# Two ticks a slot in the experts' plan, a smaller share for VectorE, new weights of the string, scaling on ScalarE, and 1 KB packets

## The chip, the cores and the metric

The kernel runs on one core of one Trainium2 chip. The metric is device time in microseconds (us); lower is better. TensorE, VectorE, ScalarE, GpSimd and SyncE each run their own instructions in program order and meet at semaphores.

## The reference

A hybrid diffusion backbone with two layers, 256 context tokens and 256 latent tokens, D = 1024, all float32. Each layer normalises, projects once (4096 gate columns included), runs four token mixers (latent attention, grouped attention with rotary, bidirectional mLSTM, Hyena convolution), merges them with sigmoid gates, and then adds PEER experts:

```python
def peer(h, wq, subkeys, u_tab, v_tab):
    q = (h @ wq).reshape(T, PEER_HEADS, 2, PEER_DK // 2)
    s = jnp.einsum('thcd,hcnd->thcn', q, subkeys)
    sv, si = lax.top_k(s, PEER_TOPK)                    # 16 of 128, twice
    cand = sv[:, :, 0, :, None] + sv[:, :, 1, None, :]  # 256 pairs
    best, pos = lax.top_k(cand, PEER_TOPK)
    ...
    act = jax.nn.gelu(jnp.einsum('thkd,td->thk', u_tab[ib], hb))
    return jnp.einsum('thk,thkd->td', (gb * act), v_tab[ib])
```

With 8 heads and 16 experts a head, each token needs 128 rows of `peer_u` and 128 of `peer_v`, 4 KB a row. Layer 0 does this for context and latent tokens (four tiles of 128 tokens), layer 1 for the latent tokens (two tiles).

## The kernel before

The program is five stages: `begin`; `alone` (the mixers of layer 0's context, and the modulations); `experts_beside` (layer 0's experts, with the latent tokens' mixers and the start of layer 1 beside them); `alone` (the latent tokens' mixers of layer 1); `experts` (its experts); `store`.

A stage is a plan: a list of (part, tick) pairs written out by hand-set places. `perform` walks the list once for each engine and calls `part.tensor(pe, i)`, `part.vector(dve, i)` and so on, so the list is the program order of every engine at once. A wait in one tick holds back all later ticks of that engine.

`Peer` is the experts' part. Its unit is the slot `n`. In each slot GpSimd issues one indirect gather of 128 `peer_u` rows (512 KB, into a ring of 5, `u_rows`) and one of `peer_v` rows (ring of 5, `v_rows`) for the expert 20 slots behind (`LV`). VectorE computes one dot (L1847, 128x1024). The weighted sum over the v rows is made in PSUM by TensorE: ScalarE builds a diagonal matrix from a coefficient (L1807), and TensorE multiplies it with the row tile (L1744; a product is four MATMUL records). For some slots, `on_dve`, VectorE does this sum instead (L1871, `out_rows += coef * v_rows`). In the first two tiles these are one in three (`v % 128 % 3 == 2`, from 8 on), 80 in all; in every run of `Peer` also ten of the last twenty.

Every 16 slots is a window: the query weights `wq` (two loads of 512 KB, L1656, packets of 512 bytes), their products (L1714, 32 MATMUL records, in every second group of eight windows), scores, and a top-k choice spread over eleven ticks of VectorE (`choose`). When `n` passes a multiple of 128, `h_rows` is made anew: TensorE turns h, ScalarE copies it out (L1799), and the next dot waits.

In `experts_beside`, a slot of `Peer` was one tick. The mixers form a string, placed by `weighed` from slot -20 to slot 222: each tick moves on by its share of the string's total `COST`. A second string (layer 1's context) goes from 284 to 460. The string's parts and ticks: Norm 6, Projection 24, Heads 32, Attention 53, Mlstm 69, Hyena 18, Gates 34 with Branches 33, Merged 9, Norm 6. `among` sorts all of it into one list.

`Attention` and `Mlstm` are chains of 16 units, one unit every three ticks (`EVERY`), each step on another engine: scores on TensorE (L828), maximum on VectorE, exponential on ScalarE, reciprocal and scaling on VectorE (L880), transposes on TensorE (L834), copy on ScalarE (L862), sum on TensorE (L842). In `alone`, attention is braided with Hyena and a few ticks of Gates.

## Time and profile before

| | |
|---|---|
| median of 3 runs | 3684.04 us (3683.51 to 3684.91) |
| the profiled execution | 3673.32 us, its span 3671.5 us, so 1.8 us lie around the span |
| busy | TensorE 2924.2 us (80%), VectorE 1986.2 (54%), GpSimd 1753.5 (48%), ScalarE 823.2 (22%) |
| granted TensorE clock, mean | 0.926 |
| moved | 1020.57 MB, 278 GB/s in the mean |
| u gathers and v gathers | 768 each |
| first gather and last dot | 601.8 and 3616.4 us |

A busy share is a mean over stages with different limits. TensorE's time of a MATMUL is modelled and includes its latency, so back-to-back matmuls overlap; the busy us of a stretch count overlapping time once. A clock of 1.00 is 2.4 GHz, the other level is 1.2 GHz. The DMA share is the busy share of 16 engines. The stretches below begin and end where the matmuls of a part of the string do: Projection to 711, Heads to 808, attention to 891, mLSTM to 1023, Hyena to 1106, Gates, Branches and Merged to 1443 us.

### The profile page before, as it was taken

To read this page: it belongs to the slowest core of one execution; us is meant where nothing else is said; L and a number is where in the kernel's file an instruction comes from. 1 tells how busy PE (TensorE), PEld (TensorE's weight loads), DVE (VectorE), ACT (ScalarE), POOL (GpSimd) and SP (SyncE) were. 2 spreads that over 40 slices of the span, in tenths; PEclk is the share of its full clock that TensorE was granted. 3 is DMA by queue.
4 is the path that set the end of the run, shared out by engine and by line. 5 is a ranking of instruction groups with operands and counts; after the bars stand their busy time and mean duration, and the time that the engine had idled before them with its cause. 6 is when DMAs were issued, how large, how long until landed. Compare 5 with 4: busy or idle time off the path is not lost. (4 is left out here: it accounts for less than half of the span.)

```text
span 3671.5 us, 32539 instructions
## 1 busy us (share of the span) xinstructions
PE 2924.2 (80%) x10351; PEld 1710.3 (47%) x10351; DVE 1986.2 (54%) x4972; ACT 823.2 (22%) x1889; POOL 1753.5 (48%) x1580
## 2 busy tenths in 40 slices
PE   5987897879967998677987777697899588777776
PEld 3655676635534665333542232275667334322222
DVE  1213344687684677765566676414334555556653
ACT  1023312124212221112222222112331122222121
POOL 0110001555375567776777777600000377777775
PEclk8998999989888999888999999999999799999998
DMA  7764125978599999998999999843222599999997
GB/s 269 241 228 147 64 87 166 350 269 273 185 344 341 342 384 368 366 367 324 386 372 345 363 352 379 318 123 105 69 69 69 197 380 381 364 359 366 371 363 275
DMA packets 417153, 1020.57 MB, mean 278 GB/s; under 512 B 30674, under 2 KB 199898, under 8 KB 416346
## 3 DMA queue, kind: packets, MB, share of 16 engines
q0 software_dynamic: 232064, 847.35, 62.2%
q1 hardware_dynamic: 184874, 171.15, 14.6%
q8 instruction: 85, 1.39, 0.2%
q14 instruction: 82, 0.67, 0.1%
q10 hardware_dynamic: 48, 0.01, 0.0%
HBM read 1015.25 MB, written 3.15 MB: 277 GB/s over the span
## 5 line engine op out<-in xcount | busy, mean ns | idle before, releaser
L1744 PE MATMUL ps<-v_rows,diag 128*128 128x512 f32 x2672 | 1367.8, 643 | 424.5 <-DMA v_rows<-in_peer_v,chosen 386.9
L1676 POOL DMA_INDIRECT u_rows<-in_peer_u,chosen x768 | 842.1, 1096 | 1268.9 <-DVE chosen L1954 814.9
L1847 DVE CUSTOM_DVE_ANT_0 u_rows<-u_rows,h_rows 128x1024 f32<-128x1024 f32 x768 | 933.9, 1220 | 513.0 <-DMA u_rows<-in_peer_u,chosen 429.8
L1683 POOL DMA_INDIRECT v_rows<-in_peer_v,chosen x768 | 882.5, 1149 | 353.8 <-issue 185.2
L1744 PEld LDWEIGHTS ps<-v_rows,diag 128*128 128x128 f32 x2672 | 495.9, 200 | 1150.4 <-DMA v_rows<-in_peer_v,chosen 697.4
L1447 PE MATMUL ps<-arena 128*128 128x256 f32 x1536 | 371.2, 397 | 32.4 <-DMA arena<-in_w_in 32.2
L1807 ACT ACTIVATE diag<-squares,coef 128x128 f32<-128x128 f32 x668 | 246.5, 397 | 653.1 <-PE ps L1744 363.9
L1447 PEld LDWEIGHTS ps<-arena 128*128 128x128 f32 x1536 | 303.9, 201 | 100.7 <-issue 47.8
L563 PE MATMUL ps<-arena 128*128 128x256 f32 (+1 forms) x896 | 217.1, 402 | 38.9 <-DMA arena<-in_w_in 21.6
L563 PEld LDWEIGHTS ps<-arena 128*128 128x128 f32 (+1 forms) x896 | 173.0, 196 | 84.9 <-issue 34.8
L1714 PE MATMUL ps<-h,wq 128*128 128x256 f32 x768 | 191.5, 399 | 24.7 <-ACT h L433 13.4
L1871 DVE SCALAR_TENSOR_TENSOR out_rows<-v_rows,coef,out_rows 128x1024 f32<-128x1024 f32 x96 | 123.4, 1285 | 119.0 <-DMA v_rows<-in_peer_v,chosen 113.1
L1714 PEld LDWEIGHTS ps<-h,wq 128*128 128x128 f32 x768 | 152.7, 201 | 72.5 <-issue 40.6
L360 POOL DMA_DIRECT2D arena<-in_ada_w x40 | 28.8, 719 | 271.2 <-PE ps L382 231.2
L1508 PE MATMUL ps<-arena 128*128 128x256 f32 x384 | 103.4, 408 | 23.3 <-DMA arena<-in_w_branch 22.4
L1775 ACT COPY subkeysT<-ps 128x256 f32<-128x256 f32 x48 | 17.9, 372 | 426.1 <-PE ps L1723 312.9
L594 DVE COPY arena<-ps 128x256 f32<-128x256 f32 (+2 forms) x28 | 11.8, 422 | 165.8 <-PE ps L563 143.2
L1508 PEld LDWEIGHTS ps<-arena 128*128 128x128 f32 x384 | 74.9, 204 | 49.5 <-issue 37.8
L1574 PE MATMUL ps<-arena 128*128 128x256 f32 x384 | 87.6, 389 | 5.9 <-DVE arena L1532 5.2
L766 DVE RECIPROCAL arena<-arena 96x512 f32<-96x512 f32 (+2 forms) x21 | 63.9, 3043 | 43.2 <-ACT arena L682 43.0
L382 PE MATMUL ps<-arena,cond 128*32 128x256 f32 x640 | 48.7, 427 | 45.4 <-DMA arena<-in_ada_w 45.4
L1574 PEld LDWEIGHTS ps<-arena 128*128 128x128 f32 x384 | 74.6, 195 | 20.6 <-DVE arena L1532 6.4
(290 smaller groups left out, 2795.1 us busy)
## 6 DMA issues: line engine op xcount, KB each, us to landing
arena<-in_w_in SPq DMA_DIRECT2D x78, 1024.0 KB, 5.2
arena<-in_ada_w POOLq DMA_DIRECT2D x40, 1024.0 KB, 6.4
wq<-in_peer_wq SPq DMA_DIRECT2D x48, 512.0 KB
arena<-in_w_branch SPq DMA_DIRECT2D x24, 512.0 KB, 3.8
arena<-in_w_out SPq DMA_DIRECT2D x12, 1024.0 KB, 5.8
u_rows<-in_peer_u,chosen POOLq DMA_INDIRECT x768
v_rows<-in_peer_v,chosen POOLq DMA_INDIRECT x768
ada_w<-in_ada_w SPq DMA_DIRECT2D x4, 2048.0 KB, 14.1
```

The source lines that it names most:

```text
L563: ins = nc.tensor.matmul(m.ps[0:n, bank, 0:T], w, h[:, k, :], start=(k == 0), stop=(k == KD - 1))
L766: self.own.link(nc.vector.reciprocal(self.tile(x.rs2, j), self.tile(x.rs2, j)))
L1447: ins = nc.tensor.matmul(m.ps[:, self.banks[i % 2], 0:T], self.ring[:, (c + self.flip) % 2, k, (i % 2) * P:(i % 2 + 1) * P], self.f.h[:, k ...
L1508: ins = nc.tensor.matmul(m.ps[:, self.banks[n % 2], 0:T], self.wb[:, n // 4 % 2, a, (k % 4) * P:(k % 4 + 1) * P], self.f.yT[:, i, a, :], s ...
L1574: ins = nc.tensor.matmul(m.ps[:, self.banks[k % 2], 0:T], self.ring[:, c % 2, j, (k % 2) * P:(k % 2 + 1) * P], self.acc[:, j, :], start=(j ...
L1676: nc.gpsimd.indirect_dma_start(x.us[:, n % self.RU, :], None, self.u_rows, bass.IndirectOffsetOnAxis(x.chosen[:, w, q:q + 1], 0)).then_inc ...
L1683: nc.gpsimd.indirect_dma_start(x.vs[:, v % self.RV, :], None, self.v_rows, bass.IndirectOffsetOnAxis(x.chosen[:, w, q:q + 1], 0)).then_inc ...
L1714: ins = nc.tensor.matmul(m.ps[:, self.QB, c * T:(c + 1) * T], x.wq[:, c, k, :], self.h[:, k, :], start=(k == 0), stop=(k == KD - 1))
L1744: ins = nc.tensor.matmul(m.ps[:, half, :], x.dg[:, (self.nth[v] - 1) % self.DIAG, :], x.vs[:, v % self.RV, half * BANK:(half + 1) * BANK], ...
L1807: nc.scalar.activation(x.dg[:, k % self.DIAG, :], m.sq[:, C_ID, :], ACT.Copy, scale=x.co[:, c:c + 1]).then_inc(self.diag_done, 1)
L1847: nc.vector.tensor_tensor_reduce(u, u, x.ht, 1.0, 0.0, ALU.mult, ALU.add, x.dots[:, at:at + 1]).then_inc(self.u_dotted, 1)
L1871: nc.vector.scalar_tensor_tensor(out=x.ob, in0=x.vs[:, v % self.RV, :], scalar=x.co[:, c:c + 1], in1=x.ob, op0=ALU.mult, op1=ALU.add).then ...
```

## The change

- `Peer` has two ticks a slot. The even one holds the weights' loads, the u gather, scores and query products, ScalarE's copies and diagonals, and the dot; the odd one the v gather, the v product, the sums' copy and VectorE's choice, coefficients and additions. The strings are placed in doubled ticks, so they can fall between the two.
- VectorE's share: `v % 3 == 2` only where the string's tick at that slot is Projection, Hyena, Gates, Branches or Merged, and from 14 to 126 in a tile.
- `COST` changes, and the second string starts at slot 290.
- `Attention`'s scaling moves from VectorE to ScalarE, as a step of its own; a unit has nine steps, and the steps behind it come a tick later. This holds in all three places where attention runs.
- `wq` is loaded as half of the rows with 256 columns (packets of 1 KB), not all rows with 128 columns. The products of the two column halves go into two banks, the second of which the transposes use too; keys are turned at -27, results at 155 and 157 (before: -23, 149 and 151).

The core of the diff:

```diff
-        self.ticks = self.EVERY * (self.n - 1) + 8
-        (self.scored, self.maxed, self.exped, self.normed, self.turned, self.turn_out, self.summed, self.y_out
-         ) = sems("scored", "maxed", "exped", "normed", "turned", "turn_out", "summed", "y_out")
+        self.ticks = self.EVERY * (self.n - 1) + 9
...
-            if s == 4:
+            if s == 5:
...
-            if s == 6:
+            if s == 7:
...
-            if s == 5:
+            if s == 4:
+                act.wait_ge(self.inverted, u + 1)
+                nc.scalar.activation(x.pr[:, u % 2, 0:n], x.pr[:, u % 2, 0:n], ACT.Copy, scale=x.st[:, 1, u:u + 1]
+                                     ).then_inc(self.normed, 1)
+            if s == 6:
...
-            if s == 7:
+            if s == 8:
...
-                self.own.link(nc.vector.reciprocal(x.st[:, 1, u:u + 1], x.st[:, 1, u:u + 1]))
-                nc.vector.tensor_scalar(x.pr[:, u % 2, 0:n], x.pr[:, u % 2, 0:n], x.st[:, 1, u:u + 1], None, ALU.mult
-                                        ).then_inc(self.normed, 1)
+                nc.vector.reciprocal(x.st[:, 1, u:u + 1], x.st[:, 1, u:u + 1]).then_inc(self.inverted, 1)
...
-        self.ticks = HEAD + self.n + 28
-        self.on_dve = [v % 128 % 3 == 2 and v % 128 >= 8 if v < 128 * aided else
-                       v >= self.n - self.LV and v % 2 == 0 for v in range(self.n)]
-        self.nth = [self.on_dve[:v + 1].count(self.on_dve[v]) for v in range(self.n)]
+        self.ticks = 2 * (HEAD + self.n + 34)
+        self.share([])
...
+        if i % 2 == 0:
+            self.ask_weights(sp, i // 2 - HEAD)
+
+    def ask_weights(self, sp, n):
+        d, l, x = self.d, self.l, self.x
...
-                at = self.head(w) * T + c * P
-                sp.dma_start(x.wq[:, c, :, :], d["peer_wq"][l].rearrange("(k p) n -> p k n", p=P)[:, :, at:at + P]
-                             ).then_inc(self.wq_in[c], 16)
+                at = self.head(w) * T
+                sp.dma_start(x.wq[:, c, :, :], d["peer_wq"][l].rearrange("(k p) n -> p k n", p=P)[
+                    :, 4 * c:4 * c + 4, at:at + T]).then_inc(self.wq_in[c], 16)
+
+    def share(self, slots):
+
+
+        late = [v for v in range(self.n - self.LV, self.n) if v % 2 == 0]
+        chosen = set(late) | {v for v in slots if 14 <= v % 128 < 127}
+        self.on_dve = [v in chosen for v in range(self.n)]
+        self.nth = [self.on_dve[:v + 1].count(self.on_dve[v]) for v in range(self.n)]
...
+        if i == 0:
+            self.enter(pool)
+        if i % 2 == 0:
+            self.ask_u(pool, i // 2 - HEAD)
+        else:
+            self.ask_v(pool, i // 2 - HEAD)
...
+        if self.turned_queries:
+            pe.wait_ge(self.q_out, self.turned_queries)
...
+        if i % 2 == 0:
+            self.ask_scores(pe, i // 2 - HEAD)
+        else:
+            self.add_v(pe, i // 2 - HEAD)
...
+        w = self.window(n, -27)
         if w is not None:
...
+        for part in range(2):
+            for c in range(2):
+                w = self.window(n, -26 + 2 * part + c)
+                if w is None or self.tile(w) % 2:
+                    continue
+                p, s = w // 16, 8 * (w // 16) + self.head(w)
+                if part == 0 and c == 0:
+                    pe.wait_ge(self.wq_in[0], 16 * (s + 1))
+                    if self.head(w) == 0:
+                        pe.wait_ge(self.normed[p].normed, KD)
+                    if w >= 1:
+                        pe.wait_ge(self.s_out, w)
+                if part == 0 and c == 1:
+                    self.free_turns(pe)
+                if part == 1 and c == 0:
+                    pe.wait_ge(self.wq_in[1], 16 * (s + 1))
+                for k in range(4):
+                    ins = nc.tensor.matmul(m.ps[:, self.QB + c, 0:T], x.wq[:, part, k, c * P:(c + 1) * P],
+                                           self.h[:, 4 * part + k, :], start=(part == 0 and k == 0),
+                                           stop=(part == 1 and k == 3))
+                if c == 1:
+                    ins.then_inc(self.q_mult, 1)
+                    self.turned_queries = s + 1
...
-        for half, at in ((0, 149), (1, 151)):
...
+        for half, at in ((0, 155), (1, 157)):
...
+        if i % 2 == 0:
+            self.copy_scores(act, i // 2 - HEAD)
+        else:
+            self.copy_sums(act, i // 2 - HEAD)
...
+        w = self.window(n, -26)
         if w is not None:
...
+        if i % 2 == 0:
+            self.dot(dve, i // 2 - HEAD)
+        else:
+            self.next_choice(dve, i // 2 - HEAD)
...
-    x.wq, x.sk, x.skT = sb("wq", [P, 2, KD, P]), sb("subkeys", [P, 2, P]), sb("subkeysT", [P, 2, P])
+    x.wq, x.sk, x.skT = sb("wq", [P, 2, KD // 2, T]), sb("subkeys", [P, 2, P]), sb("subkeysT", [P, 2, P])
...
-COST = {Norm: 2.0, Projection: 3.8, Heads: 1.6, Attention: 0.8, Mlstm: 0.8, Hyena: 3.3, Gates: 3.8, Branches: 1.0,
-        Merged: 3.8, Filters: 2.0}
+COST = {Norm: 2.0, Projection: 3.5, Heads: 1.8, Attention: 1.1, Mlstm: 1.1, Hyena: 3.3, Gates: 3.3, Branches: 1.0,
+        Merged: 3.3, Filters: 2.0}
...
-        peer = Peer(nc, sems, m, mod, d, l, [0, CTX], h2, x, (2, 3), [], 2)
+        peer = Peer(nc, sems, m, mod, d, l, [0, CTX], h2, x, (2, 3), [])
...
-        first = weighed(string, HEAD - 20, HEAD + 222, cost)
+        first = weighed(string, 2 * (HEAD - 20), 2 * (HEAD + 222), cost)
+        products = (Projection, Hyena, Gates, Branches, Merged)
+        beside = lambda n: type(max((a for a in first if a[0] <= n), key=lambda a: a[0], default=first[0])[1][0])
+        peer.share([v for v in range(256) if v % 3 == 2 and beside(2 * (HEAD + v + peer.LV)) in products])
...
-        second = weighed(whole(norm_n) + whole(proj_n) + whole(heads_n) + whole(filt), HEAD + 284, HEAD + 460, cost)
+        second = weighed(whole(norm_n) + whole(proj_n) + whole(heads_n) + whole(filt), 2 * (HEAD + 290),
+                         2 * (HEAD + 460), cost)
```

## Rows read from the trace of the kernel before

**Rows 1.** Windows: us, engines' busy us (instructions), granted clock, DMA share, GB/s.

```profile
554.00:711.00 157.00, 136.78 (x589) 109.64 (x590) 74.98 (x214) 31.46 (x82) 44.61 (x43) 0.93 0.73 246
711.00:808.00 97.00, 65.43 (x168) 30.58 (x166) 87.37 (x157) 28.30 (x57) 54.71 (x50) 0.86 0.85 294
808.00:891.00 83.00, 76.18 (x323) 43.70 (x324) 63.92 (x164) 33.60 (x85) 41.84 (x40) 0.97 0.79 265
891.00:1023.00 132.00, 120.30 (x493) 69.49 (x493) 94.75 (x297) 41.97 (x95) 56.06 (x51) 0.87 0.66 216
1023.00:1106.00 83.00, 57.16 (x150) 30.08 (x149) 73.25 (x167) 14.03 (x32) 62.96 (x54) 0.85 0.96 353
1106.00:1443.00 337.00, 293.22 (x1069) 204.97 (x1068) 212.86 (x520) 69.87 (x147) 211.15 (x182) 0.93 0.97 359
...
2895.00:3662.00 767.00, 558.11 (x1284) 230.44 (x1284) 449.30 (x1138) 145.99 (x350) 559.94 (x507) 0.94 0.97 359
```

**Rows 2.** The same windows, instructions on u_rows; VectorE's are the dots.

```profile
711.00:808.00 97.00, 27.83 (x23) 28.80 (x25) 0.86 0.85 294
808.00:891.00 83.00, 23.98 (x20) 22.14 (x20) 0.97 0.79 265
891.00:1023.00 132.00, 30.69 (x26) 30.85 (x26) 0.87 0.66 216
...
1106.00:1443.00 337.00, 109.51 (x91) 107.83 (x91) 0.93 0.97 359
```

**Rows 3.** The same windows, instructions on v_rows: TensorE, its loads, VectorE, GpSimd.

```profile
711.00:808.00 97.00, 35.66 (x68) 13.58 (x66) 10.28 (x8) 25.91 (x25) 0.86 0.85 294
808.00:891.00 83.00, 25.53 (x52) 9.84 (x52) 7.68 (x6) 19.70 (x20) 0.97 0.79 265
891.00:1023.00 132.00, 40.16 (x71) 15.27 (x72) 11.51 (x9) 25.21 (x25) 0.87 0.66 216
...
1106.00:1443.00 337.00, 117.86 (x251) 46.48 (x250) 34.10 (x27) 103.32 (x91) 0.93 0.97 359
```

**Rows 4.** Timeline of TensorE beside attention: start, us, instructions.

```profile
837.16 1.88 PE L1744 MATMUL ps<-v_rows,diag 128*128 128x512 f32 x4
838.97 1.09 PE L842 MATMUL ps<-arena,vm 128*64 128x128 f32 x8
839.99 1.12 PE L828 MATMUL ps<-km,arena 96*128 96x512 f32 x2
```

**Rows 5.** TensorE's waits, 711 to 808: us, times, longest.

```profile
PE ps L736 <- DVE arena L768: 20.4, 6, 5.5
```

**Rows 6.** TensorE's waits, 1106 to 1443.

```profile
PE ps L1447 <- DMA arena<-in_w_in: 19.9, 4, 11.6
PE ps L1508 <- DMA arena<-in_w_branch: 13.3, 1, 13.3
```

**Rows 7.** The first windows again, instructions on wq.

```profile
808.00:891.00 83.00, 9.80 (x41) 7.44 (x42) 0.97 0.79 265
891.00:1023.00 132.00, 14.87 (x56) 11.13 (x55) 0.87 0.66 216
```

**Rows 8.** The page's costliest groups, VectorE's additions.

```profile
L1871 DVE SCALAR_TENSOR_TENSOR out_rows<-v_rows,coef,out_rows 128x1024 f32<-128x1024 f32 x96 | 123.4, 1285 | 119.0 <-DMA v_rows<-in_peer_v,chosen 113.1
```

**Rows 9.** Windows of `alone`: attention, then mLSTM.

```profile
2574.00:2678.00 104.00, 91.32 (x427) 65.96 (x425) 39.78 (x97) 36.61 (x84) 0.00 (x0) 0.93 0.18 60
2678.00:2805.00 127.00, 117.52 (x576) 83.55 (x577) 53.80 (x197) 42.47 (x81) 0.00 (x0) 0.94 0.17 55
```

**Rows 10.** TensorE's waits, 2574 to 2678.

```profile
PE ps L842 <- ACT arena L862: 7.4, 11, 0.7
```

**Rows 11.** Groups of ScalarE, 2574 to 2678: busy us, mean ns, idle before.

```profile
L862 ACT COPY arena<-ps 128x512 f32<-128x512 f32 x16 | 9.3, 583 | 41.5 <-PE ps L834 41.5
```

**Rows 12.** Weights' DMA queue, 2900 to 3100: packets, MB, share.

```profile
q1 hardware_dynamic: 9672, 4.85, 8.6%
```

**Rows 13.** The same, 2350 to 2870.

```profile
q1 hardware_dynamic: 38896, 40.83, 25.0%
```

More of the change, by code:

```diff
@@ L816, in hop @@
     def hop(self, i):
-        return [(u, i - self.EVERY * u) for u in range(self.n) if 0 <= i - self.EVERY * u <= 7]
+        return [(u, i - self.EVERY * u) for u in range(self.n) if 0 <= i - self.EVERY * u <= 8]
     def tensor(self, pe, i):
@@ L1695, in tensor, with ask_scores @@
     def tensor(self, pe, i):
[L1696 to L1697 removed]
         if i == 0:
             self.enter(pe)
[L1700 to L1718 removed]
+        if i % 2 == 0:
+            self.ask_scores(pe, i // 2 - HEAD)
+        else:
+            self.add_v(pe, i // 2 - HEAD)
+    def ask_scores(self, pe, n):
+        nc, m, x = self.nc, self.m, self.x
+        ident = m.sq[:, C_ID, :]
+        w = self.window(n, -27)
         if w is not None:
@@ L1735, in tensor, with add_v @@
             ins.then_inc(self.s_mult, 1)
+        for half, at in ((0, -2), (1, 0)):
+            t, r = divmod(n - at, 128)
+            if r == 0 and 0 <= t < self.n // 128:
+                self.free_turns(pe)
+                pe.wait_ge(self.normed[t // 2].normed, KD)
+                for k in range(4):
+                    ins = nc.tensor.transpose(m.ps[:, self.TB, k * P:(k + 1) * P],
+                                              self.h[:, 4 * half + k, (t % 2) * P:(t % 2 + 1) * P], ident)
+                ins.then_inc(self.h_turned, 1)
+                self.turned_rows += 1
+        for half, at in ((0, 155), (1, 157)):
+            t, r = divmod(n - at, 128)
+            if r == 0 and 0 <= t < self.n // 128:
+                self.free_turns(pe)
+                pe.wait_ge(self.o_copied, t + 1)
+                for k in range(4):
+                    ins = nc.tensor.transpose(m.ps[:, self.TB, k * P:(k + 1) * P],
+                                              x.ob[:, (4 * half + k) * P:(4 * half + k + 1) * P], ident)
+                ins.then_inc(self.o_turned, 1)
+                self.turned_out += 1
+    def add_v(self, pe, n):
+        nc, m, x = self.nc, self.m, self.x
         v = n - self.LV + 1
@@ L1775, in scalar @@
             nc.scalar.copy(x.skT.rearrange("p c n -> p (c n)"), m.ps[:, self.TB, 0:2 * P]).then_inc(self.sk_out, 1)
+        w = self.window(n, -22)
+        if w is not None:
             if self.tile(w) % 2 == 0:
@@ L1826, in vector, with dot, next_choice @@
     def vector(self, dve, i):
-        nc, m, x, n = self.nc, self.m, self.x, i - HEAD
+        if i % 2 == 0:
+            self.dot(dve, i // 2 - HEAD)
+        else:
+            self.next_choice(dve, i // 2 - HEAD)
+    def dot(self, dve, n):
+        nc, m, x = self.nc, self.m, self.x
+        if 0 <= n < self.n:
+            if n % 128 == 0:
+                dve.wait_ge(self.h_out, 2 * (n // 128 + 1))
+            g = n // 16
+            if n % 16 == 0 and g >= 4:
+                dve.wait_ge(self.gelu_done, g - 3)
+            dve.wait_ge(self.u_in[n % self.RU], 16 * (n // self.RU + 1))
+            u, at = x.us[:, n % self.RU, :], 16 * (g % 4) + n % 16
+            nc.vector.tensor_tensor_reduce(u, u, x.ht, 1.0, 0.0, ALU.mult, ALU.add, x.dots[:, at:at + 1]
+                                           ).then_inc(self.u_dotted, 1)
+        for half, at in ((0, 156), (1, 158)):
+            t, r = divmod(n - at, 128)
+            if r == 0 and 0 <= t < self.n // 128:
+                dve.wait_ge(self.o_turned, 2 * t + half + 1)
+                lo, kind = self.passes[t // 2] + (t % 2) * P, self.kind[t // 2]
+                for k in range(4):
+                    kk = 4 * half + k
+                    ins = nc.vector.scalar_tensor_tensor(
+                        out=m.resid[:, kk, lo:lo + P], in0=m.ps[:, self.TB, k * P:(k + 1) * P],
+                        scalar=self.mod[:, 5 * KD + kk, kind:kind + 1], in1=m.resid[:, kk, lo:lo + P], op0=ALU.mult,
+                        op1=ALU.add)
+                ins.then_inc(self.o_added, 1)
+    def next_choice(self, dve, n):
+        nc, m, x = self.nc, self.m, self.x
         w = self.window(n, -19)
@@ L1838, in vector @@
             nc.vector.tensor_scalar(x.share[:, w % 4, :], x.ex, x.dn, None, ALU.mult).then_inc(self.shared, 1)
-        if 0 <= n < self.n:
-            if n % 128 == 0:
-                dve.wait_ge(self.h_out, 2 * (n // 128 + 1))
-            g = n // 16
-            if n % 16 == 0 and g >= 4:
-                dve.wait_ge(self.gelu_done, g - 3)
-            dve.wait_ge(self.u_in[n % self.RU], 16 * (n // self.RU + 1))
-            u, at = x.us[:, n % self.RU, :], 16 * (g % 4) + n % 16
-            nc.vector.tensor_tensor_reduce(u, u, x.ht, 1.0, 0.0, ALU.mult, ALU.add, x.dots[:, at:at + 1]
-                                           ).then_inc(self.u_dotted, 1)
         if n % 16 == 1 and 17 <= n <= self.n + 1:
@@ L1878, in vector @@
                                     ).then_inc(self.o_copied, 1)
-        for half, at in ((0, 150), (1, 152)):
-            t, r = divmod(n - at, 128)
-            if r == 0 and 0 <= t < self.n // 128:
-                dve.wait_ge(self.o_turned, 2 * t + half + 1)
-                lo, kind = self.passes[t // 2] + (t % 2) * P, self.kind[t // 2]
-                for k in range(4):
-                    kk = 4 * half + k
-                    ins = nc.vector.scalar_tensor_tensor(
-                        out=m.resid[:, kk, lo:lo + P], in0=m.ps[:, self.TB, k * P:(k + 1) * P],
-                        scalar=self.mod[:, 5 * KD + kk, kind:kind + 1], in1=m.resid[:, kk, lo:lo + P], op0=ALU.mult,
-                        op1=ALU.add)
-                ins.then_inc(self.o_added, 1)
     def choose(self, dve, w):
```

62 lines of the change are left out of this document (13 added, 49 removed).

## The prediction

> **What bounds the kernel now.** I read the busy slices first: the DMA digits are 9 almost everywhere in both expert stages, but 7 and 8 in the first third of `experts_beside`. Then I cut that stage into stretches, one for each part of the string [rows 1]. The reader should see two regimes. In the last stage, and from 1023 us on, the DMA share is 0.96 or 0.97: gathers set the pace, and a slot costs 0.97 x 767 / 256 = 2.9 us of DMA [rows 1]. Beside Heads, attention and mLSTM the share is 0.85, 0.79 and 0.66, and the dots show the pace: 23 slots in 97 us, 20 in 83, 26 in 132, so 4.2, 4.2 and 5.1 us a slot [rows 2]. DMA idles there for 15 + 17 + 45 = 77 us. That is what a better placing could win at most, since the bytes stay.
>
> Who holds those stretches? Beside Heads VectorE is busy 87.4 of 97 us, and TensorE waits 20.4 us for its normalised heads [rows 1, 5]. Beside attention and mLSTM it is TensorE: 76.2 of 83 and 120.3 of 132 us [rows 1]. It is no modelled fullness: in the timeline one operation starts as the last lets go (837.16, 838.97, 839.99), a v product taking 1.8 us of issue [rows 4]. So in these two stretches work given to TensorE is paid for. Beside Gates both are near the limit: DMA 0.97, TensorE 293.2 of 337 us busy and waiting 19.9 + 13.3 us for weights [rows 1, 6].
>
> **Where the slots go.** The string's total cost was 6x2.0 + 24x3.8 + 32x1.6 + 53x0.8 + 69x0.8 + 18x3.3 + 34x3.8 + 33x1.0 + 9x3.8 + 6x2.0 = 519.8, over 242 slots. It becomes 535.2 with 3.5, 1.8, 1.1, 1.1, 3.3, 3.3, 3.3 for the changed ones and 54 ticks of attention. Each part's slots are its cost x 242 / total: Heads 23.8 to 26.0, attention 19.7 to 26.9, mLSTM 25.7 to 34.3, Hyena 27.7 to 26.9, Gates to Merged 91.4 to 79.1, Projection ends at slot 23.5 instead of 28. The layout before agrees with the dots counted (23, 20, 26, 91) [rows 2]. So 18 slots move into the three stretches with idle DMA, 12 out of Gates, and 5 out of Projection.
>
> **VectorE's share.** Of 80 additions in the first two tiles 30 stay: v 92 to 125 and 143 to 194. One costs VectorE 1.285 us [rows 8]. As a product it costs TensorE 35.7 / 17 = 2.1 us beside Heads, 25.5 / 13 = 1.96 beside attention, 40.2 / 18 = 2.24 beside mLSTM (four records are one product) [rows 3], and 1.8 at full clock [rows 4]. By the layout 31 of the 50 fall before the end of Merged. The other 19 fall where gathers set the pace, and TensorE carries nearly all products of the last stage in 558 of 767 us [rows 1]: nothing.
>
> **The terms, stretch by stretch** (change of length):
>
> Projection: the slots 23.5 to 28 leave it, with some three products of 1.8 us and 16 `wq` records of 0.24 [rows 7]. TensorE is full there [rows 1]: -7 (0 to -9).
>
> Heads: VectorE 87.4 - 8 x 1.285 + 3 dots of 1.3 = 81. TensorE 65.4 + 9 x 2.1 + 16 records x 0.24 = 88. DMA 0.85 x 97 + 3 x 2.9 = 91. I take 94: -3 (-6 to +5).
>
> Attention: products 13 to 27, `wq` records 41 to 64. TensorE 76.2 + 14 x 1.96 + 23 x 0.24 = 109 busy us [rows 1, 3, 7]; most latencies overlap more when it is full, and it has 7 us idle. I take 107: +24 (+19 to +33). DMA wants only 0.79 x 83 + 7 x 2.9 = 86.
>
> mLSTM: products 18 to 34, `wq` records 56 to 32. TensorE 120.3 + 16 x 2.24 - 24 x 0.27 = 150 at the granted clock of 0.87; at the 0.97 of the attention stretch it is 134 [rows 1, 3, 7]. Idle are 11.7 us now. The bounds are 134 and 161. An idle TensorE was what went before the low clock in the trace, and it will idle less, so I take the middle, 142, and 2 us of idle: +12 (+2 to +29).
>
> Hyena: one slot less, nine additions stay: -1.
>
> Gates to Merged: 12 slots less are 12 x 2.9 = 35 us if DMA sets it. TensorE alone gives only 5 products x 1.9 = 10, if all its 33 us of waiting for weights stay [rows 6]. These waits are DMA queued behind gathers, and the renewal of `h_rows` at slots 126 to 128 no longer follows directly on Gates' first tick (slot 125, now 137.5). So nearer the first: -27 (-10 to -35).
>
> The sum of the string is -7 - 3 + 24 + 12 - 1 - 27 = -2 us: it wins in one place what it pays in the other.
>
> **Scaling on ScalarE.** A scaled copy of 128x512 is not in the trace; the plain copy takes 0.583 us [rows 11], which I take (0.4 to 0.7), against 0.49 on VectorE. ScalarE is busy 36.6 of 104 us in `alone`, so it is covered; without that cover it would be 16 x 0.6 = 9 us in each attention. Behind it in ScalarE's order stands, a tick later, the next unit's exponential, for which TensorE's next scores wait. What changes is TensorE's order: the transposes were followed directly by the sum that needs their copy, and it waited 11 times 0.7 us, 7.4 in all [rows 10]. Now the next unit's scores come between. Part of this turns into waiting for the exponential: -4 over the two `alone` stages (0 to -10).
>
> **Packets.** The queue moved 4.85 MB in 8.6% of 200 us where packets average 501 bytes, 3.55 us a MB, and 40.83 MB in 25.0% of 520 us where they average 1050 bytes, 3.18 us a MB [rows 12, 13]. A load of 0.524 MB saves 0.19 us. Of 48 loads 32 run where gathers set the pace: 6 us, and as the share there is 0.97 and not 1 I take -4 (0 to -9). The Trainium skill (DMA: Bandwidth & Descriptors, Specifications) has 512 bytes as the least transfer for line rate; by that rule this part brings nothing. The trace speaks against it, but with other traffic in both windows.
>
> **Other edits at nothing.** The second bank makes a query product wait for ScalarE's copy of the keys, one slot old: 0, or 8 windows beside the string x 0.7 = 6 us. The two ticks a slot change only what stands ahead of what, by at most a dot or a choice step of some 1 us; results turned at 155 have a slot's distance to all that need them. The second string starts 6 slots later in a stretch that gathers fill.
>
> **Sum.** -2 - 4 - 4 = -10 us. The profiled execution goes from 3673.3 to 3663 us, the median of the runs, 10.7 us higher, from 3684.0 to **3674 us**.
>
> **Rivals.**
> (a) *TensorE pays in full, slower.* Attention takes 116 and mLSTM 161 us (busy us plus today's idle, clock 0.87), and the order in `alone` wins nothing: 33 + 29 - 38 (the other stretches) - 4 = +20, 3704 us. For it: TensorE's 92% and 91% in these two. Against: a product has been filling waits of the chains too. It decides once the two stretches together exceed 215 + 42 = 257 us. Chance 0.27.
> (b) *The chains set the pace, not TensorE.* In `alone` the same 69 ticks of mLSTM take 127 us with no expert work at all [rows 9], so products might slip into gaps: attention 102, mLSTM 134, Gates -35, `alone` -7: -7 - 3 + 19 + 2 - 1 - 35 - 7 - 4 = -36, 3648 us. Against: the gates and branches fill TensorE there too (117.5 of 127). Chance 0.17.
> (c) *Nothing won beside Gates.* The waits for weights stay, the stretch shrinks by 15: +2, 3686 us. Chance 0.22.
> (d) *Packets are no price.* By the rows only if the other traffic made the difference: -6, 3678 us. The rule of the DMA page cited above is this case. Chance 0.08.
> My forecast has 0.26. Faster by more than 0.2% (7.4 us, about what a measurement of this kernel tells from none) are the forecast, (b) and a little of the others: 0.45. Within are (c), (d) and edges: 0.27. Slower: (a) and the far end of (c), 0.28. The range runs from just below (b) to just above (a): 3645 to 3705. The forecast's own is 3662 to 3684.
>
> **What would show it.** Right: between dots 23 and 49, 76, 110 the stretches are near 94, 107 and 144 us; Gates to Merged near 310; DMA share beside attention below 0.85 still, TensorE above 0.93 there; 718 products; the waits of the sum for its copy in `alone` nearly gone; `wq` packets at 3.2 us a MB. Wrong: mLSTM at 155 or more with the clock at 0.87, or Gates above 320 us; or a new wait of TensorE for the keys' copy or of VectorE for `h_rows`.

## The result, and the profile after

The changed kernel takes 3613.04 us (median of 9 runs, 3603.30 to 3630.10) where the kernel before takes 3679.04 (10 runs, 3666.89 to 3684.91): a ratio of 0.9832, 95% interval 0.981 to 0.9853, so 62 us or 1.7% less (the medians alone differ by 66 us; the ratio is taken over interleaved runs). I had forecast 3674, 10 us less, with a range from 3645. The direction was right, the size a sixth of what came, and the result lies outside the range. The profiled executions take 3673.3 and 3612.0 us: 61.3 us is what the stretches must explain.

First the windows of [rows 1], cut at the same places: Projection, Heads, attention, mLSTM, Hyena, Gates to Merged; then the last stage's dots, and mLSTM in `alone` (columns as there).

```profile
550.00:691.00 141.00, 121.14 (x531) 100.03 (x532) 65.94 (x194) 27.18 (x71) 34.43 (x33) 0.92 0.67 230
691.00:789.00 98.00, 88.92 (x251) 45.59 (x249) 80.76 (x155) 33.14 (x73) 60.50 (x55) 0.95 0.92 323
789.00:893.00 104.00, 103.35 (x406) 57.45 (x407) 61.64 (x172) 48.69 (x120) 56.48 (x56) 1.00 0.89 301
893.00:1031.00 138.00, 134.51 (x538) 71.44 (x536) 100.78 (x327) 46.10 (x110) 64.51 (x65) 0.98 0.75 250
1031.00:1117.00 86.00, 58.47 (x160) 29.91 (x160) 73.16 (x176) 15.60 (x36) 66.29 (x56) 0.88 0.96 361
1117.00:1426.00 309.00, 280.04 (x1030) 199.59 (x1031) 185.89 (x454) 61.89 (x132) 175.49 (x158) 0.95 0.97 353
2845.00:3559.00 714.00, 515.93 (x1223) 212.33 (x1221) 434.29 (x1122) 139.13 (x339) 535.27 (x492) 0.97 0.98 370
...
2626.00:2762.00 136.00, 127.01 (x575) 89.89 (x576) 53.84 (x197) 42.24 (x81) 0.00 (x0) 0.86 0.16 51
```

Attention grew from 83 to 104 us and mLSTM from 132 to 138, Gates to Merged fell from 337 to 309. TensorE is busy 103.35 of 104 us beside attention at a granted clock of 1.00: full. The products in these windows, answering to [rows 3] (four records are one):

```profile
550.00:691.00 141.00, 2.04 (x5) 1.11 (x6) 0.00 (x0) 5.91 (x6) 0.92 0.67 230
691.00:789.00 98.00, 56.55 (x116) 22.30 (x115) 0.00 (x0) 29.77 (x28) 0.95 0.92 323
789.00:893.00 104.00, 50.45 (x106) 18.54 (x107) 0.00 (x0) 28.62 (x28) 1.00 0.89 301
893.00:1031.00 138.00, 68.33 (x140) 24.57 (x138) 0.00 (x0) 33.92 (x32) 0.98 0.75 250
```

From the page, answering to [rows 8]: 2872 records are 718 products, and VectorE keeps 46 of 96 additions.

```profile
L1802 PE MATMUL ps<-v_rows,diag 128*128 128x512 f32 x2872 | 1416.7, 621 | 410.6 <-DMA v_rows<-in_peer_v,chosen 339.8
L1941 DVE SCALAR_TENSOR_TENSOR out_rows<-v_rows,coef,out_rows 128x1024 f32<-128x1024 f32 x46 | 59.0, 1283 | 50.6 <-DMA v_rows<-in_peer_v,chosen 50.4
```

Where the time went, in us between the same events of each profiled execution (the start of a part, or a dot of VectorE). A single stretch scatters by some 3 to 4 us between kernels that are the same there. The last stage scatters by 10: it takes 720.9 to 730.4 us in five kernels (before, weights_only, att_order, only_att, att_engine) that do not differ in it. So the table says where to look, and the ratios say whether it is so.

```
                      before weights_only keys_early dot_first att_order  after share_half
attention, 1st alone    91.8         91.8       92.4      92.4      82.5   81.3       83.4
Projection             134.7        121.4      133.5     133.4     132.5  118.7      121.1
Heads                   97.3        103.0       97.9      99.4     100.3   98.0       97.9
attention               82.8         96.7       85.2      85.2      84.0  103.4       86.3
mLSTM                  132.4        133.4      129.9     126.7     136.2  138.9      133.5
Hyena                   83.0         83.8       84.4      81.4      84.8   85.5       84.2
Gates to Merged        336.9        312.9      340.4     333.3     334.2  309.0      314.0
... to dot 256         130.3        128.7      134.6     132.3     132.7  121.7      121.7
dots 256 to 304        141.1        141.3      138.5     140.1     139.3  136.9      141.1
dots 304 to 352        161.0        164.7      149.2     158.8     160.6  151.7      148.4
dots 352 to 511        468.4        471.0      471.6     462.3     467.2  461.1      470.1
attention, 2nd alone   103.8        103.8      103.8     103.8      95.3   98.1       96.4
mLSTM, 2nd alone       173.1        173.3      173.2     173.3     180.0  182.3      173.5
to dot 512              43.4         43.5       39.4      42.4      43.1   36.6       37.8
dots 512 to 767        721.9        726.9      717.2     715.1     720.9  713.9      712.8
```

From before to after, Projection to Merged gave 13.6 us (I had 2), attention in `alone` 10.5 + 5.7 (I had 4), the stretches from Merged to dot 511 29.4 and the last stage with its head 14.8 (I had 4, for packets). Against that mLSTM in `alone`, which I had left as it was, took 9.2 us more. The largest gap lies where I had priced packets alone, and two edits that I had costed at nothing act there.

### The profile page after: what moved, and what is told of

The parts are those of the page before. It is cut to its first block and busy times, and to the rows that moved or that the text cites. A ratio compares the mean times of both kernels' runs of the same rounds, so it can differ in the third digit from the quotient of the medians.

```text
span 3609.4 us, 33041 instructions
## 1 busy us (share of the span) xinstructions
PE 2952.4 (82%) x10551; PEld 1720.4 (48%) x10551; DVE 1910.5 (53%) x4874; ACT 852.8 (24%) x1982; POOL 1714.3 (47%) x1580
## 5 line engine op out<-in xcount | busy, mean ns | idle before, releaser
L1802 PE MATMUL ps<-v_rows,diag 128*128 128x512 f32 x2872 | 1416.7, 621 | 410.6 <-DMA v_rows<-in_peer_v,chosen 339.8
L1695 POOL DMA_INDIRECT u_rows<-in_peer_u,chosen x768 | 827.4, 1077 | 1208.3 <-DVE chosen L2012 804.5
L1802 PEld LDWEIGHTS ps<-v_rows,diag 128*128 128x128 f32 x2872 | 512.6, 193 | 1153.3 <-DMA v_rows<-in_peer_v,chosen 659.0
L1705 POOL DMA_INDIRECT v_rows<-in_peer_v,chosen x768 | 857.9, 1117 | 386.1 <-PE ps L1802 189.3
L1853 ACT ACTIVATE diag<-squares,coef 128x128 f32<-128x128 f32 x718 | 260.7, 396 | 547.9 <-PE ps L1802 233.4
L1755 PE MATMUL ps<-h,wq 128*128 128x256 f32 x768 | 183.8, 386 | 13.3 <-ACT h L433 13.0
L1941 DVE SCALAR_TENSOR_TENSOR out_rows<-v_rows,coef,out_rows 128x1024 f32<-128x1024 f32 x46 | 59.0, 1283 | 50.6 <-DMA v_rows<-in_peer_v,chosen 50.4
```

Of the source, the lines that this page charges most:

```text
L1695: nc.gpsimd.indirect_dma_start(x.us[:, n % self.RU, :], None, self.u_rows, bass.IndirectOffsetOnAxis(x.chosen[:, w, q:q + 1], 0)).then_inc ...
L1705: nc.gpsimd.indirect_dma_start(x.vs[:, v % self.RV, :], None, self.v_rows, bass.IndirectOffsetOnAxis(x.chosen[:, w, q:q + 1], 0)).then_inc ...
L1755: ins = nc.tensor.matmul(m.ps[:, self.QB + c, 0:T], x.wq[:, part, k, c * P:(c + 1) * P], self.h[:, 4 * part + k, :], start=(part == 0 and ...
L1802: ins = nc.tensor.matmul(m.ps[:, half, :], x.dg[:, (self.nth[v] - 1) % self.DIAG, :], x.vs[:, v % self.RV, half * BANK:(half + 1) * BANK], ...
L1853: nc.scalar.activation(x.dg[:, k % self.DIAG, :], m.sq[:, C_ID, :], ACT.Copy, scale=x.co[:, c:c + 1]).then_inc(self.diag_done, 1)
L1941: nc.vector.scalar_tensor_tensor(out=x.ob, in0=x.vs[:, v % self.RV, :], scalar=x.co[:, c:c + 1], in1=x.ob, op0=ALU.mult, op1=ALU.add).then ...
```

## The experiments

Ratios are to the kernel before, over interleaved runs of both on one chip, with 95% intervals. The runs stand in five groups, each on its own chip, so two ratios of different groups are compared with both intervals in mind. Two kernels are told apart here only by some 0.3 to 0.4%, 10 to 13 us.

### One part alone

**ticks_only**: before with the two ticks a slot, and with the order within a slot that comes with them.

> The kernel before with one part of the change: two ticks a slot, the strings placed in doubled ticks; the share of VectorE (from 14 on in a tile), the weights, the scaling, the packets and the start at 284 are the old ones. Theory A (the finer order is worth something by itself, above all where gathers set the pace and in the last stage): 20 to 40 us faster than before. Theory B (the order inside a slot is worth nothing; the gain beyond my sum comes from the query weights' new load, order and banks): within 7 us of before. My prediction had 0 for this part.

0.9957 (0.9935 to 0.9979): a gain of 0.43%, 16 us, where I had nothing. It lies between theory B (within 7 us) and theory A (20 to 40).

**only_att**: before with attention's part of the diff.

> The kernel before with the scaling of attention on ScalarE alone. My sum: 4 us faster (0 to 10), none of it in the expert stages. If it is over 12 us faster, this part was mis-sized and not only in alone.

0.9976 (0.9962 to 0.9990), 9 us. The two attentions in `alone` take 82.4 and 94.7 us for 91.8 and 103.8, so the stretches win 18 us and the kernel half of it.

**only_wq**: before with the query weights' part: k-halves with 1 KB packets, two banks, keys turned at -27, results at 155 and 157, VectorE's additions from 14 on in a tile, second string from 290.

> The kernel before with the query weights' part alone (1 KB packets, two banks, keys turned at -27, results at 155 and 157, VectorE's share from 14 on, second string from 290). Packets alone: 3 to 9 us faster. If the order and the later start matter too (the stall around the second string's first projection, the head of the last stage): 15 to 30 us faster.

0.9978 (0.9958 to 0.9999), 8 us, the size expected of packets alone. But the gain lies in one stretch: dots 304 to 352 take 148.7 us for 161.0.

**weights_only**: before with the new `COST`.

```
-COST = {Norm: 2.0, Projection: 3.8, Heads: 1.6, Attention: 0.8, Mlstm: 0.8, Hyena: 3.3, Gates: 3.8, ..., Merged: 3.8
+COST = {Norm: 2.0, Projection: 3.5, Heads: 1.8, Attention: 1.1, Mlstm: 1.1, Hyena: 3.3, Gates: 3.3, ..., Merged: 3.3
```

> The kernel before with only the string's new weights: one tick a slot, old share of VectorE, old packets and order, scaling on VectorE. The same weights with the other parts were worth 22 to 28 us (the changed kernel with old share and old weights 3637 us, with old share and new weights 3609). Theory C (the gain stands by itself: idle DMA beside attention and mLSTM is filled and slots leave Gates): 3656 to 3664 us, ratio 0.993 to 0.995; Projection near 121, attention near 100, Gates to Merged near 310 us. Rival G (it needs the other parts: TensorE was the limit beside attention as my sum had it): 3675 to 3690 us.

0.9942 (0.9919 to 0.9964), 3661 us, as theory C had it: the largest single part. From Projection to Merged it wins 15.9 us, more than the whole change does there (13.6). Beside attention it gives back 14 us, not 24, beside mLSTM 1.

### One part undone

**all_but_ticks**: before with everything but the two ticks and the new share of VectorE.

> The kernel before with the new weights of the string, the scaling on ScalarE, the 1 KB packets with their banks and turns, and the start at 290, but one tick a slot and the old share of VectorE (from 14 on). Theory A: 20 to 35 us faster, about half of the change. Theory B: 45 us faster or more, nearly the whole change.

0.9821 (0.9793 to 0.9849), 66 us: theory B, nearly the whole change. So the two ticks and the new share together bring nothing that can be seen once the other parts are in.

**old_share**: the changed kernel, the share set back to every third addition.

> The changed kernel with VectorE's old share of one in three in both first tiles (from 14 on). My sum priced the 50 products that TensorE got at some 35 us of the string's time (attention and mLSTM TensorE-bound): then this kernel is 15 to 35 us faster than the changed one. If VectorE's additions delay the chains as much as the products fill TensorE, it is within 7 us of it. If additions cost more, it is slower.

0.9804 (0.9776 to 0.9833): if anything 0.3% faster than the changed kernel, not resolved, and less than the 15 us that my sum asked for at least. Against all_but_ticks, from which it differs by the two ticks alone, it is 6 us faster with 10 us either side: in this company the ticks' gain is not resolved. By stretch the old share wins 5.8 us beside attention and 5.0 beside mLSTM and loses 6.8 beside Heads (104.8).

**old_cost**: old_share with the old weights too.

> The changed kernel with VectorE's old share (from 14 on) and the old weights of the string; two ticks, scaling on ScalarE, packets and the start at 290 stay. It stands against old_share. Theory C (the weights are the large part: 18 slots moved into stretches where DMA idled are worth up to 2.9 us each when VectorE's share stays): 20 to 40 us slower than old_share. My sum, which had TensorE give it all back: within 7 us of it.

0.9863 (0.9839 to 0.9887): theory C. Against old_share the weights are worth 0.6%, as they are alone.

**old_att**: the changed kernel, attention as before.

> The changed kernel with the scaling of attention back on VectorE. By my sum 4 us slower (0 to 10); over 12 us slower if the later transposes matter beside the experts too.

0.9899 (0.9870 to 0.9928): attention's part is worth 0.67% in this company, 0.24% alone; the intervals leave room for 0.4% in both. More than 12 us was my sign that the later transposes matter beside the experts too, but attention there is hardly shorter than in the changed kernel (102.2 us for 103.4), so the rest is not explained.

**old_wq**: the changed kernel, the query weights' part set back.

> The changed kernel with the old load of the query weights (512-byte packets), one bank, keys turned at -23 and results at 149 and 151. Theory A: 3 to 9 us slower than the changed kernel (packets alone, 4 by my sum). Theory B: 20 us slower or more, half of it in the last stage.

0.9868 (0.9842 to 0.9894): the part is worth 0.36%, 13 us, between theory A (3 to 9) and theory B (20 or more).

### Packets or order

The query weights' part has two things in it that I had priced apart: packets (4 us) and the keys' earlier turning (nothing). **old_packets** has the old loads and the new order.

> The changed kernel with one thing undone: the query weights are loaded as before, 512-byte packets, one load for each half of the columns; the keys are still turned at slot -27 and copied at -26, and the results turned at 155 and 157. Theory O (what the query-weight part gains, 0.36% in the changed kernel, is SyncE's order: the key load no longer waits for the keys' late turning, so the second string's first w_in load goes out at once): as the changed kernel, ratio 0.983 +- 0.002, slots 304 to 352 near 150 us, and TensorE's wait for w_in at the second string's start below 5 us, though packet time per load is that of before. Theory P (the packets): 0.986 to 0.987, that stretch near 160 us, the wait for w_in some 15 us.

0.9862 (0.9835 to 0.9888), and dots 304 to 352 take 159.5 us: for theory P, though TensorE's wait for `w_in` is 10.7 us, between the two theories. But both of its loads wait for TensorE's last query product, the first of them two slots later than in the changed kernel, and TensorE waited 10.8 us for `wq` in the last stage. **split2** and **split4** change only the packets.

```
-                sp.dma_start(x.wq[:, c, :, :], ...[:, 4 * c:4 * c + 4, at:at + T]).then_inc(self.wq_in[c], 16)
+                for j in range(2):
+                    sp.dma_start(x.wq[:, c, :, 128 * j:128 * j + 128], ...[
+                        :, 4 * c:4 * c + 4, at + 128 * j:at + 128 * j + 128]).then_inc(self.wq_in[c], 16)
```

> The changed kernel, each load of the query weights cut in two halves of the columns: 512-byte packets as before, and nothing else changed (same buffer, same waits, same products), one more DMA issue a load on SyncE's queue. Theory P (size of the packets: more of them pass the engines that the gathers fill): 0.985 to 0.987, last stage 5 to 10 us longer than the 713.9 of the changed kernel between its first and its last dot, TensorE waiting for the query weights there. Theory O (order only): 0.983 as the changed kernel, last stage within 3 us.

> As split2 with each load cut in four: 256-byte packets, 4 times as many as in the changed kernel. Theory P: the dose is three times that of split2 in packets, 0.990 or more, last stage 20 us longer. Theory O: 0.983 to 0.985.

split2 0.9821 (0.9789 to 0.9853), split4 0.9862 (0.9832 to 0.9893). The weights' queue between the first and last dot of the last stage, in the changed kernel, split2 and split4 (packets, MB, share of the engines):

```profile
q1 hardware_dynamic: 8812, 6.95, 3.0%
```

```profile
q1 hardware_dynamic: 14096, 6.95, 3.4%
```

```profile
q1 hardware_dynamic: 24649, 6.95, 4.2%
```

The same bytes in 1.6 times the packets hold the engines longer (3.4% x 715 / 6.95 = 3.5 us a MB for 3.1), and the stretch takes 714.6 us for 713.9. So 512-byte packets show no cost here; the 4 us that I had forecast are too few to be seen in either number. 256-byte ones cost 0.4% against split2 on the same chip (15 us, with 11 either side), little of it in the last stage (717.0): dots 304 to 352 take 165.2 us for 152.3. SyncE's queue in split4 shows what is there, eight issues ahead of `w_in`, in 19.85 us. The first three take 0.4 to 0.5 us each, the others 1.1 to 5.2, so 2.5 is their mean (start, us):

```profile
1662.18 19.85 SPq L1662 DMA_DIRECT2D wq<-in_peer_wq  x8
1682.07 11.82 SPq L532 DMA_DIRECT2D arena<-in_w_in  x2
```

and TensorE waits 16.4 us for `w_in` at the second string's start, 7.9 in split2 and 2.6 in the changed kernel.

**keys_early**: the kernel before with the keys' turning moved, and with what comes with it: results at 155 and 157, VectorE's additions from 14 on in a tile, and the second string from slot 290, six later. The cut shows the first two.

```
-        w = self.window(n, -23)      # after the query products
+        w = self.window(n, -27)      # ahead of them; its copy at -26 instead of -22
...
-        for half, at in ((0, 149), (1, 151)):
+        for half, at in ((0, 155), (1, 157)):
```

> The kernel before with only the keys turned at slot -27 and copied at -26 instead of -23 and -22, and what that asks for (results turned at 155 and 157, VectorE's first addition of a tile at 14, second string from slot 290); loads, packets, banks and products as before. Theory O: 0.997 to 0.998, as the whole query-weight part alone (0.9978), TensorE's wait for w_in at the start of the second string below 5 us instead of 19. Theory P: 1.000 +- 0.001, the wait may shrink but the stretch does not.

0.9950 (0.9925 to 0.9975), with the old packets and banks: more than theory O asked for. only_wq, which holds all of this edit, gained 0.22%; the two intervals overlap, so the size lies somewhere in between. SyncE's queue of the kernel before, and of keys_early:

```profile
1651.54 0.37 SPq L1648 DMA_DIRECT2D subkeys<-in_peer_subkeys  x1
1651.95 1.39 SPq L1656 DMA_DIRECT2D wq<-in_peer_wq  x2
1697.29 0.37 SPq L1648 DMA_DIRECT2D subkeys<-in_peer_subkeys  x1
1697.70 1.66 SPq L1656 DMA_DIRECT2D wq<-in_peer_wq  x2
1699.41 42.88 SPq L532 DMA_DIRECT2D arena<-in_w_in  x3
```

```profile
1689.69 0.37 SPq L1648 DMA_DIRECT2D subkeys<-in_peer_subkeys  x1
1695.56 7.17 SPq L1656 DMA_DIRECT2D wq<-in_peer_wq  x2
1710.71 1.00 SPq L532 DMA_DIRECT2D arena<-in_w_in  x2
```

Before, the load of the keys waits in SyncE's queue until TensorE has turned the last keys, at slot -23 and behind the query products of -26 to -23. That is the very slot at which the next load of keys stands in the plan, so SyncE can't run ahead of TensorE there. When the load goes, the two `wq` loads and the second string's first `w_in` start behind it within 2.1 us (1697.29 to 1699.41). That `w_in` issue alone takes 10.9 us where it takes 0.4 in keys_early, and TensorE waits for the last of them (first row before, second keys_early):

```profile
PE ps L563 <- DMA arena<-in_w_in: 19.0, 1, 19.0
```

```profile
PE ps L563 <- DMA arena<-in_w_in: 2.6, 1, 2.6
```

With the keys turned first the loads are spread over 21 us. Dots 304 to 352: 161.0 to 149.2 us.

Is it the keys or the later start of the second string? old_wq answers: it starts at 290 too, but turns the keys at -23. It takes 162.2 us for these dots and waits as the kernel before does:

```profile
PE ps L563 <- DMA arena<-in_w_in: 15.5, 1, 15.5
```

So the place of the keys makes this stretch shorter, and the start at 290 doesn't.

### The scaling: order or engine

**att_order** keeps the scaling on VectorE and moves the later steps by a tick; **att_engine** moves the scaling to ScalarE and leaves the steps at 4 to 7.

> The kernel before with attention's transposes, copy, sum and result a tick later as in the changed kernel, but the scaling still on VectorE right behind the reciprocal. With scaling on ScalarE and this order the two attention stretches without expert work became 9.5 and 9 us shorter (91.8 to 82.4, 103.8 to 94.7), the whole 0.24%. Theory R (order: TensorE no longer stands in the sum waiting for its copy, 7.4 us in one of them): nearly all of it here, 84 and 96 us. Rival S (VectorE in order: reciprocal and scaling, both waiting for the exponential, held the next unit's maximum): 90 us or more and 102 or more, and the gain appears when the engine changes with the old order.

> The kernel before with attention's scaling on ScalarE at tick 4 of a unit, and transposes, copy, sum and result at 4, 5, 6 and 7 as before. Theory R (order): the sum still follows its transposes directly and waits for the copy, and the scaling's longer hop is added: 92 and 104 us or more, as before. Rival S (engine): 84 and 96 us.

TensorE's waits in the second attention of `alone`, before, att_order and att_engine:

```profile
PE ps L842 <- ACT arena L862: 7.4, 11, 0.7
PE ps L828 <- ACT arena L856: 4.3, 2, 3.0
```

```profile
PE ps L828 <- ACT arena L856: 5.6, 6, 1.9
...
PE ps L842 <- ACT arena L862: 0.9, 1, 0.9
```

```profile
PE ps L842 <- ACT arena L866: 7.4, 11, 0.7
PE ps L828 <- ACT arena L856: 4.0, 3, 2.4
```

att_order: 82.5 and 95.3 us; att_engine: 92.3 and 99.8. The order is the cause of the first stretch's gain and of most of the second's, as theory R says; of the 9 us of the second, the engine alone gives 4. For the whole kernel the two are 0.9998 (0.9979 to 1.0016) and 0.9973 (0.9956 to 0.9991), so the 18 us of the stretches did not show in att_order's runs, and what the order is worth to the whole kernel is not shown. One candidate is the stretch behind it: mLSTM in `alone` took 170.7 to 175.9 us or 180.0 to 183.6. It was long in 6 of the 12 profiled kernels with the new order and in 1 of the 8 with the old. The same 127 us of instructions, in split2, against the changed kernel's row above:

```profile
2630.00:2757.00 127.00, 117.59 (x574) 83.08 (x572) 52.49 (x194) 41.84 (x81) 0.00 (x0) 0.93 0.17 55
```

The granted clock was 0.93 there and 0.86 in the long one. Whether attention's new order brings that about is open.

### The order within a slot

**dot_first**: the kernel before, one tick a slot, VectorE's dot placed ahead of the choice's steps and TensorE's v product last.

> The kernel before, one tick a slot, with the order within a slot turned as in the changed kernel: VectorE's dot ahead of the steps of the choice, TensorE's v product last. Theory D (the order within the slot is what the two ticks gain: u_rows come free by a choice step earlier, and the gathers start earlier): 0.995 to 0.997, the last stage some 5 us shorter. Rival M (the finer mixing with the string, half a slot's work at a time): 0.999 to 1.001 here.

0.9962 (0.9937 to 0.9986), about what the two ticks give (0.9957), as theory D says. So the order alone gives a gain of that size; whether the finer mixing adds to it is left open by the intervals. Last stage, before (to its last dot) and dot_first:

```profile
2895.00:3616.00 721.00, 527.52 (x1230) 219.82 (x1231) 432.20 (x1116) 142.49 (x340) 541.15 (x490) 0.95 0.99 367
```

```profile
2881.00:3596.00 715.00, 520.06 (x1232) 217.46 (x1232) 433.04 (x1122) 141.80 (x340) 526.94 (x490) 0.96 0.99 370
```

These 6 us are within the scatter of that stage; over all profiled kernels it takes 724.5 us in the mean of the eight with the old order and 718.3 in the mean of the twelve with the new one.

### Where VectorE's share pays

**share_not_heads**, then **share_half**: the changed kernel with

```
-        peer.share([v for v in range(256) if v % 3 == 2 and beside(...) in products])
+        step = lambda v: {Heads: 0, Attention: 2, Mlstm: 2}.get(beside(2 * (HEAD + v + peer.LV)), 3)
+        peer.share([v for v in range(256) if step(v) and v % step(v) == step(v) - 1])
```

(share_not_heads has 3 in place of both 2).

> The changed kernel with VectorE's one in three beside everything but Heads, so beside attention and mLSTM too. If the additions taken from VectorE cost where TensorE is full (attention and mLSTM: after against old share +5.8 and +5 us) and pay where VectorE is full (Heads -7): 3600 to 3606 us, 0.979 to 0.981, attention near 98, mLSTM near 134, Heads near 98. Rival (differences of that size are scatter between executions): 3608 to 3613.

> The changed kernel with VectorE taking one addition in three beside products, none beside Heads, and every second beside attention and mLSTM. With one in three beside those two (share_not_heads) the string was 17 us shorter than in the changed kernel: attention 96.8 for 103.4, mLSTM 129.3 for 138.9, the whole 0.9816. If TensorE is still the limit there: attention near 94, mLSTM near 127, ratio 0.980 to 0.981. Rival (VectorE's in-order queue then holds dots and attention's maxima): attention 97 or more, ratio 0.982 or more.

0.9816 (0.9786 to 0.9846) and 0.9773 (0.9731 to 0.9815), 3602.9 and 3587.8 us. share_half has the best median of all kernels, though its interval still touches the changed kernel's. share_not_heads is not told apart from the changed kernel. share_half's windows of attention and mLSTM, and below them their v rows:

```profile
785.00:871.00 86.00, 81.02 (x354) 47.80 (x353) 74.24 (x184) 45.11 (x107) 65.66 (x54) 1.00 0.95 342
871.00:1004.00 133.00, 118.78 (x471) 66.10 (x470) 119.46 (x345) 41.67 (x94) 75.65 (x68) 0.86 0.80 274
```

```profile
785.00:871.00 86.00, 25.63 (x54) 9.56 (x55) 16.09 (x13) 30.43 (x27) 1.00 0.95 342
871.00:1004.00 133.00, 42.47 (x73) 15.29 (x72) 21.71 (x17) 40.70 (x34) 0.86 0.80 274
```

With 13 products of 26.5 handed to VectorE the attention stretch falls from 103.4 to 86.3 us, 1.3 us a product, and the DMA share rises from 0.89 to 0.95. There TensorE was the bound, and VectorE had the room. Attention came lower than forecast (94), mLSTM did not: 133.5 us where I expected 127 and where one addition in three (share_not_heads) gave 129.3. In that window VectorE is busy 119 of 133 us and the clock is 0.86, for 0.93 in share_not_heads, so the second dose paid beside attention alone.

## Why the prediction was wrong, step by step

**What bounds the kernel: right.** Idle DMA beside the three parts, TensorE full beside attention and mLSTM, gathers elsewhere. For attention share_half shows it directly.

**Where the slots go: right.** 26, 28 and 34 dots lie in the three stretches (26.0, 26.9, 34.3 forecast), 80 in Gates to Merged (79.1), and 718 products.

**Projection -7: mis-sized, it was -16.** I let three products and 16 `wq` records leave it. The v records on TensorE fell from 29 to 5 and those on `wq` from 128 to 96: six products of 1.85 us and 32 records of 0.25, some 19 us, and TensorE's busy time fell by 15.6. My rows had neither count for this stretch.

**Heads -3 and attention +24: nearly right.** Heads +0.7, TensorE and VectorE busy 88.9 and 80.8 us as forecast (88, 81); attention +20.6 with 106 records of product for the 108 forecast. Its DMA share is 0.89, not below 0.85.

**mLSTM +12: +6.5.** A product took 68.33 / 35 = 1.95 us where I charged 2.24. The granted clock was 0.98, not 0.87: TensorE idled less and the clock was higher. My low end for this, 134 busy us, is what came (134.5).

**Gates to Merged -27: right**, -27.9. Waits for weights fell from 33.2 to 19.9 us. Rival (c) is out.

**String -2: -13.6**, mostly by Projection and mLSTM. The new weights alone win 15.9 us of the string and 0.58% of the kernel; the new share gives some of that back beside attention and mLSTM, which I had inside the sum.

**Scaling -4: mis-sized, -16 in the two stretches.** In the stretches the mechanism was right: the sum's wait for its copy fell from 7.4 to 0.9 us, and att_order shows that the order does it. I took that wait of one stage for the whole prize and then halved it. The other stage had 5.1 us of it too, and the two together won more than both waits. Why is not shown. VectorE's wait for the exponential also fell, but its wait for the scores rose by as much, so it waits as long as before (second attention, before and after):

```profile
DVE arena L879 <- ACT arena L856: 39.6, 16, 6.8
DVE arena L874 <- PE ps L828: 18.6, 12, 3.5
```

```profile
DVE arena L878 <- PE ps L828: 36.9, 14, 9.0
DVE arena L883 <- ACT arena L856: 20.5, 11, 4.9
```

The scaled copy took 724 ns on ScalarE, above my 400 to 700, and cost nothing that shows. For the whole kernel the part measured 0.24% alone and 0.67% undone.

**Packets -4: no sign of it.** Their time on the engines fell by more than I took, 8.5% of 200 us for 5.73 MB, 3.0 us a MB for 3.55, and no time followed: split2 is at 0.9821. Rival (d) fits this step, though 4 us can't be told from nothing. The Trainium skill (DMA: Bandwidth & Descriptors, Specifications) puts the least transfer for line rate at 512 bytes. The kernel's time in split2 agrees with that; the queue's rows do so only in part, with 3.5 us a MB at 512 bytes against 3.1 at 1 KB, and 4.3 at 256 in split4, whose lost time lay in SyncE's issues.

**"Other edits at nothing": the step that failed most.** It held two gains. keys_early measures 0.50% and dot_first 0.38%, 18 and 14 us; the parts that hold them measure 0.22% (only_wq) and 0.43% (ticks_only) alone, and 0.36% (old_wq) and 0.17% (old_share against all_but_ticks, not resolved) in company. So the two are worth a third to a half of what was won. The stretches from the end of Merged to dot 511 say the same: 900 to 906 us in the five kernels with neither edit, 889 to 894 in the three with the keys' but not the order's, 894 and 895 in the two with the order's but not the keys', 869 to 887 in the ten with the two ticks and nearly all of the rest.

For the keys I weighed only the new bank's wait and wrote that the second string starts in a stretch that gathers fill. I did not read SyncE's queue around that start, where four issues started within 2.1 us behind one wait and the last of them took 10.9. For the two ticks I counted that an instruction moves by one other, some 1 us, once; it moves so at every choice step of the whole stage. That `u_rows` come free later each time would explain the gain, but no trace singles it out; the ratio of dot_first shows that the order pays, and not by which wait.

The singles come near the result: weights 0.58, two ticks 0.43, attention 0.24 and the query weights' part 0.22 add up to 1.5%, for 1.7%, with 0.15 to 0.25 either side of each. With the narrower keys_early and dot_first in the places of the two that hold them it is 1.7%, a closer match than such intervals can support. Rivals: (a) is out (the two stretches took 242 us, the turn was at 257); (b), the chains, came near in size for other reasons, since its +19, +2 and -7 are closer than mine but TensorE was full, not in gaps.

## What to carry to other kernels

An edit of order has its price in what stands behind it in the queue, at every repetition: list for each moved instruction what was queued behind its waits, SyncE's loads above all, before writing "nothing". Take the counts that leave a stretch from the trace by tile, as those that enter. And where a stage has one full engine and another with room, move work by the part it runs beside, not by a rule for the whole: VectorE's additions paid beside attention and not beside Heads (104.8 us with them, 98.0 without).

## What the runs showed of the hardware

DMA issues on SyncE's queue took 0.4 to 0.5 us each at most places and far longer where several stood close together: 1.1 to 5.2 us for five of split4's eight loads of 128 KB, 10.9 for the `w_in` issue of the kernel before. So cutting a load into four can delay the load behind it by more than its packets cost. A packet of 1 KB held an engine for less time a byte than one of 512 (3.0 against 3.5 us a MB) with no gain in a stretch at a DMA share of 0.98. And the same mLSTM code took 127 us at a granted clock of 0.93 and 136 at 0.86, in one place of the program, from one kernel to the next.
